# Experts of a mixture in turns of three column tiles, the third for further tokens from a fifth weight buffer

## The chip, the cores and the metric

The kernel runs on one core of one Trainium2 chip. The metric is the device time of one execution in microseconds, as the median over runs. Times inside an execution come from the hardware profiler; they count from the start of the span of that one execution.

## The reference

Two blocks follow each other on 256 tokens of width 1024, in f32. The part that matters here is the mixture of experts in the first block: 32 experts in four groups of eight, each with a gate and an up matrix of 1024 by 256 and a down matrix of 256 by 1024. A token takes the best group and in it the best two experts, so there are 512 pairs of token and expert.

```python
def hier_moe(h, w_group, b_group, w_expert, b_expert, w_gate_e, w_up_e, w_down_e):
    ...
    glob_idx = g_idx * EXPERTS_PER_GROUP + e_idx
    gates = jnp.sum(jax.nn.one_hot(glob_idx, N_EXPERTS, dtype=jnp.float32) * w[..., None],
                    axis=1).astype(h.dtype)
    y = jnp.zeros_like(h)
    for e in range(N_EXPERTS):
        a = jax.nn.silu(h @ w_gate_e[e]) * (h @ w_up_e[e])
        y = y + gates[:, e:e + 1] * (a @ w_down_e[e])
    return y
```

Before it stand the first block's attention and convolution, behind it the second block: two layers with two wide feed-forwards each, a recurrence in the first and a pooling in the second.

## The kernel before

The kernel is written out by hand, one program for each engine, and the programs meet at semaphores. Weights come on SyncE's DMA queue in the order of use. Where TensorE needs f32 precision at the fast rate, ScalarE and VectorE split operands into a rounded upper part and a lower part, and products are made of the parts. The experts' own products (gate and up, down) are plain f32; each of them shows as two matmul instructions in the trace.

Each expert has 64 slots in `SLOTS`, and a token goes into a slot by its rank among the tokens of the expert. VectorE writes a mask of tokens by slots for a *set* of eight experts (512 slots, `spread_set`, L1947): once as ones (`one_hot`) and once with the gate's value (`gated_hot`). TensorE then gathers: `choose` (L845) multiplies the tokens' upper and lower parts with the mask, for one chunk of 128 of the 1024 rows at a time, four products of 512 columns; ScalarE and VectorE copy the result to `chosen` (L1361, L2014).

The experts run in *pairs*, the two experts of a pair in the two 64-column halves of TensorE. There are 20 pairs: 16 for the 32 experts and four (`N_PAIRS`) for further tokens, if an expert has more than 64. `place_others` (L1973) computes on VectorE which expert each of the further blocks belongs to, and GpSimd loads those weights with an indirect transfer whose index is out of bounds for an unused block (L2407 to L2413). For the last set `spread_others` (L1999) writes the masks. The four pairs run through whether they hold tokens or not.

For each pair p TensorE's program (L945) goes: `gate_up(p)` (L861), 16 products of 512 columns for the two experts into bank 0; `turn_hot(p)` (L883), two transposes of the gated mask; `combine(p - 1)` (L920), 16 products that add the pair before to the tokens; `turn_hidden(p)` (L895); two chunks of `choose` for the next set, if there is one; and `down(p)` (L902), eight products into banks 2 and 3. VectorE (L2027) makes from the transposed mask a mask of ones and each slot's gate, the product of the two halves of the hidden rows (L2036), a chunk's copy, and the lower part of the block (L2049); ScalarE (L1371) makes the activation, the transposed hidden rows, the other chunk's copy and the upper part of the block (L1392).

The four weight buffers `expert_w` hold two pairs. `load_experts` (L397) loads each expert in three pieces of 1 MB on SyncE's queue, in order: the first waits until the gate and up products of the pair two before are done, the third until its down products are done. The weights of the next feed-forward use the same memory, and SyncE waits for the last two pairs before it loads them (L416 to L420).

Of the kernel before, what the change touches and what calls it, by code (L numbers as in the profile page):

```python
# [21 lines left out]
P = 128  # L22
T = 256
# [53 lines left out]
M_ROW = M_SLOT + SET  # L77
M_BLOCK = M_ROW + 1
M_END = M_BLOCK + 8
# [100 lines left out]
def build(nc, a, consts, out):  # L180

    ctx = ExitStack()
    with ctx:
# [108 lines left out]
        other_in = [signal(f"other_in{i}") for i in range(4)]  # L292
        expert_in = [[signal(f"expert_in{i}_{part}") for part in range(3)] for i in range(4)]
# [49 lines left out]
        hidden_t = [scratch(2 * P).rearrange("p (k n) -> p k n", k=2) for _ in range(2)]  # L343
# [12 lines left out]
        slot_gate = scratch(N_PAIRS)  # L356
        route_c = var[:, 0:NR]
        TURN_BANK = (5, 7, 6, 0)
        index_f = scratch(8)
        with nc.sbuf_tensor("index_i", [P, 8], I32) as index_i:  # L360
# [3 lines left out]
        slot_no = moe_c[:, M_SLOT:M_SLOT + SET]  # L364
        row_no = moe_c[:, M_ROW:M_ROW + 1]
        block_no = moe_c[:, M_BLOCK:M_BLOCK + 8]

        def expert_of(block):
            buffer = expert_w[block % 4]
            return (buffer[:, 0:2 * SLOT].rearrange("p (k n) -> p k n", k=KD),  # L370
                    buffer[:, 2 * SLOT:].rearrange("p (k n) -> p k n", k=2))
# [25 lines left out]
        def load_experts(L):  # L397
            for e in range(EXPERTS):
                p, b = e // 2, e % 4
                for part in range(3):  # L400
                    if e < 4 and part == 0:
                        L.wait_ge(w_used.sem, w_used.at(E["out", max(e, 1)]))
                    if p >= 2 and part == 0:
                        L.wait_ge(moe.pe.sem, moe.pe.at(("gate_up", p - 2)))
                    if p >= 2 and part == 2:
                        L.wait_ge(moe.pe.sem, moe.pe.at(("down", p - 2)))
                    L.dma_start(expert_w[b][:, part * SLOT:(part + 1) * SLOT],
                                a["experts"][e * P:(e + 1) * P, part * SLOT:(part + 1) * SLOT]
                                ).then_inc(expert_in[b][part].sem, expert_in[b][part].up(e, 16))

        def sync_program(L):
            L.dma_start(x_tok, a["x"].rearrange("(t p) d -> p t d", p=P)).then_inc(
                x_in.sem, x_in.up("x", 16))
            for i, (_, _, k, width, _) in enumerate(entries):
                j = i - N_RAW
                if i == E["ffn1_0", "unit", 0]:  # L416
                    load_experts(L)
                    L.wait_ge(moe.pe.sem, moe.pe.at(("down", N_PAIRS - 2)))
                if i == E["ffn1_0", "unit", 2]:
                    L.wait_ge(moe.pe.sem, moe.pe.at(("down", N_PAIRS - 1)))  # L420
# [20 lines left out]
        def tensor_program(T_):  # L441
# [403 lines left out]
            def choose(g, k, b):  # L845
# [11 lines left out]
            def before_pair(p, odd):  # L857
                return ("chosen", 0, KD - 2 + odd) if p == 0 else (
                    "chosen", (p - 1) // PER_SET + 1, 2 * ((p - 1) % PER_SET) + odd)

            def gate_up(p):  # L861
                g, c0 = p // PER_SET, p % PER_SET * 2 * SLOTS
                if p % PER_SET == 0:
                    T_.wait_ge(moe.dve.sem, moe.dve.at(("chosen", g, KD - 1)))
                if p <= PER_SET * LAST_SET:
                    T_.wait_ge(moe.act.sem, moe.act.at(before_pair(p, 0)))
                else:
                    T_.wait_ge(moe.act.sem, moe.act.at(("hidden_t", p - 1)))
                for k in range(KD):
                    if k % 4 == 0:  # L870
                        for b in (2 * p, 2 * p + 1):
                            arrived = (expert_in[b % 4][k // 4] if b < EXPERTS
# [1740 lines left out]
```

## Time and profile before

| what | value |
|---|---|
| median of 3 runs | 1605.71 us (1605.31 to 1606.97) |
| the profiled execution's own time | 1607.0 us |
| its span, first to last instruction | 1605.4 us |
| mean granted clock of TensorE | 0.941 |
| instructions | 22743 |
| bytes read from HBM | 337.24 MB |

A granted clock of 1.00 is TensorE's full 2.4 GHz, 0.50 is 1.2 GHz. In the timeline a line is a group of instructions of one kind that follow each other: its start, the time from there to the end of its last instruction, the engine, the kernel's line, what is written from what, and how many. PE is TensorE's matmuls, PEld its weight loads, DVE VectorE, ACT ScalarE, POOL GpSimd, SP SyncE. A matmul's end is modelled and overlaps the next one, so the distance between starts is the better measure. In brackets at the end of a line stands how long the engine was idle before it and who released it.

### The profile page before, as it was taken

How to read it: one execution, taken by the hardware profiler on the slowest of the kernel's cores; microseconds unless marked ns; L12 is line 12 of the kernel's file. 1: busy time of each engine (PE TensorE's matmuls, PEld its weight loads, DVE VectorE, ACT ScalarE, POOL GpSimd, SP SyncE). 2: the span in 40 equal slices, each digit the busy share in tenths (PEclk: the TensorE clock that was granted, in tenths of full speed). 3: DMA queues.
4: the chain of work that ended last, by engine and by line, in shares of the span. 5: the costliest groups of instructions: out<-in, count | busy, mean ns of one | idle time of the engine just before them, and what ended most of it. 6: DMA issues, size and time to landing. Idle time of an engine off the chain costs nothing.

```text
span 1605.4 us, 22743 instructions
## 1 busy us (share of the span) xinstructions
PE 1459.1 (91%) x9377; PEld 1146.4 (71%) x9377; DVE 924.3 (58%) x1416; ACT 680.1 (42%) x993; POOL 99.2 (6%) x119
## 2 busy tenths in 40 slices
PE   5797786999999989999895899999799998999995
PEld 3774546444444458888894888888788888888885
DVE  2524334331332157876775778876668866688663
ACT  2432341211111145554445555555455555555542
POOL 1001101000000110000000010000100004000001
PEclk7888868999999999999998899999899999999997
DMA  7341267599997045545722245545345554355520
GB/s 294 139 158 55 106 270 314 201 408 422 421 421 327 1 166 202 191 176 210 282 105 79 100 142 185 202 168 200 139 150 205 186 189 177 137 185 201 193 106 27
DMA packets 45579, 314.60 MB, mean 196 GB/s; under 512 B 7011, under 2 KB 7012, under 8 KB 8484
## 3 DMA queue, kind: packets, MB, share of 16 engines
q1 hardware_dynamic: 42464, 307.12, 50.3%
q10 hardware_dynamic: 1476, 4.61, 0.8%
q0 software_dynamic: 1536, 1.42, 0.3%
q8 instruction: 74, 1.21, 0.3%
q14 instruction: 29, 0.24, 0.0%
HBM read 337.24 MB, written 1.05 MB: 211 GB/s over the span
## 4 chain that ended last, share of the span: by engine, by line
PE 85%; DVE 6%; ACT 4%; DMA 2%; issue 1%; POOL 1%; ACTq 0%; POOLq 0%; DVEq 0%; SPq 0%
PE psum L471 31%; PE psum L472 16%; PE psum L877 9%; PE psum L913 4%; PE psum L444 4%; PE psum L446 3%; PE psum L445 3%; PE psum L926 2%; PE psum L853 2%; DVE w_lo L1608 1%; PE psum L662 1%; DMA raw<-in_stream 1%; PE psum L1053 1%; PE psum L541 1%; ACT w_hi L1162 1%
## 5 line engine op out<-in xcount | busy, mean ns | idle before, releaser
L471 PE MATMUL psum<-a_both,w_hi 128*128 128x512 f32 x1408 | 500.1, 400 | 8.2 <-DVE a_both L1655 8.2
L1608 DVE TENSOR_TENSOR w_lo<-raw,w_hi 128x2048 fp32r<-128x2048 f32 x168 | 381.9, 2286 | 135.3 <-ACT w_hi L1162 135.3
L472 PE MATMUL psum<-a_both,w_lo 128*128 128x256 f32 x1408 | 395.5, 281 | 0.0
L1162 ACT ACTIVATE w_hi<-raw 128x2048 fp32r<-128x2048 f32 x168 | 317.0, 1901 | 48.2 <-PE psum L446 45.2
L471 PEld LDWEIGHTS psum<-a_both,w_hi 128*128 128x128 f32 x1408 | 265.3, 188 | 74.6 <-issue 9.8
L472 PEld LDWEIGHTS psum<-a_both,w_lo 128*128 128x128 f32 x1408 | 266.8, 189 | 0.1
L471 PE MATMUL psum<-h_all,w_hi 128*128 128x512 f32 x704 | 244.6, 392 | 0.0
L444 PE MATMUL psum<-a_both,w_hi 128*128 128x256 f32 (+1 forms) x560 | 166.6, 298 | 48.4 <-issue 20.8
L472 PE MATMUL psum<-h_all,w_lo 128*128 128x256 f32 x704 | 196.8, 280 | 0.0
L445 PE MATMUL psum<-a_both,w_hi 128*128 128x256 f32 (+1 forms) x560 | 164.1, 293 | 0.0
L446 PE MATMUL psum<-a_both,w_lo 128*128 128x256 f32 (+1 forms) x560 | 163.9, 293 | 0.0
L471 PEld LDWEIGHTS psum<-h_all,w_hi 128*128 128x128 f32 x704 | 132.2, 188 | 29.2
L444 PEld LDWEIGHTS psum<-a_both,w_hi 128*128 128x128 f32 (+1 forms) x560 | 112.9, 202 | 51.1 <-issue 33.5
L877 PE MATMUL psum<-expert_w,arena 128*64 128x512 f32 x640 | 140.8, 592 | 0.8 <-DVE arena L2018 0.8
L472 PEld LDWEIGHTS psum<-h_all,w_lo 128*128 128x128 f32 x704 | 132.2, 188 | 0.0
L1425 ACT ACTIVATE h_all<-hid 128x256 fp32r<-128x256 f32 x88 | 36.8, 418 | 194.2 <-DVE hid L2122 194.2
L445 PEld LDWEIGHTS psum<-a_both,w_hi 128*128 128x128 f32 (+1 forms) x560 | 113.0, 202 | 0.1
L446 PEld LDWEIGHTS psum<-a_both,w_lo 128*128 128x128 f32 (+1 forms) x560 | 112.5, 201 | 0.1
L877 PEld LDWEIGHTS psum<-expert_w,arena 128*64 128x64 f32 x640 | 45.9, 137 | 92.0 <-issue 90.8
L2372 POOL TENSOR_TENSOR dense_squares<-dense_squares 128x256 f32<-128x256 f32 x63 | 51.6, 820 | 967.2 <-ACT dense_squares L1179 963.8
L2049 DVE SCALAR_TENSOR_TENSOR h_lo<-psum,arena,h_hi 128x512 fp32r<-128x512 f32 x40 | 28.2, 746 | 90.3 <-ACT h_hi L1392 90.3
L913 PE MATMUL psum<-expert_w,arena 128*64 128x512 f32 x320 | 73.1, 599 | 1.9 <-ACT arena L1380 1.9
(341 smaller groups left out, 1600.0 us busy)
## 6 DMA issues: line engine op xcount, KB each, us to landing
raw<-in_stream SPq DMA_DIRECT2D x191, 1024.0 KB, 4.8
expert_w<-in_experts SPq DMA_DIRECT2D x96, 1024.0 KB, 12.2
arena<-in_bands ACTq DMA_DIRECT2D x1, 3840.0 KB, 13.8
expert_w<-in_taps SPq DMA_DIRECT2D x1, 2048.0 KB, 7.8
arena<-in_x SPq DMA_DIRECT2D x1, 1024.0 KB, 6.1
out<-arena SPq DMA_DIRECT2D x2, 512.0 KB, 2.7
raw<-in_stream SPq DMA_DIRECT2D x1, 768.0 KB, 6.7
raw<-in_stream SPq DMA_DIRECT2D x1, 640.0 KB, 7.2
```

The source lines that it names most:

```text
L444: T_.matmul(dst, wh, xh, start=first, stop=False, skip_group_check=not check)
L445: T_.matmul(dst, wh, xl, start=False, stop=False, skip_group_check=not check)
L446: return T_.matmul(dst, wl, xh, start=False, stop=last, skip_group_check=not check)
L471: T_.matmul(bank[b][:, :], wh, x, start=first, stop=False, skip_group_check=True)
L472: return T_.matmul(bank[b][:, 0:T], wl, x[:, 0:T], start=False, stop=last, skip_group_check=True)
L853: last = T_.matmul(bank[b][:, :], x[:, t, k * P:(k + 1) * P], hot[:, t, :], start=n == 0 and t == 0, stop=n == 1 and t == TT - 1)
L877: last = T_.matmul(bank[0][n * SLOTS:(n + 1) * SLOTS, :], chosen[g % 2][:, k, c0 + n * SLOTS:c0 + (n + 1) * SLOTS], w[:, k, :], start=k == ...
L913: last = T_.matmul(bank[2 + half][n * SLOTS:(n + 1) * SLOTS, :], hidden_t[p % 2][:, k, n * SLOTS:(n + 1) * SLOTS], w[:, k, half * 512:(hal ...
L1162: S.activation(w_hi[n % N_SPLIT][:, 0:size], raw[i % N_RAW][:, 0:size], ACT.Copy).then_inc(hi_made.sem, hi_made.up(i))
L1425: S.activation(h_all[:, u, 0:T], h[:, 0, :], ACT.Copy).then_inc(st.act.sem, st.act.up(("hid_hi", u)))
L1608: V.tensor_tensor(w_lo[n][:, 0:size], raw[i % N_RAW][:, 0:size], w_hi[n][:, 0:size].bitcast(F32), ALU.subtract).then_inc(lo_made.sem, lo_m ...
L2372: G.tensor_tensor(sq[:, 0, :], sq[:, 0, :], sq[:, k, :], ALU.add).then_inc(st.pool.sem, st.pool.up((key, k)))
```

## The change

An expert has 32 slots instead of 64. There are 16 turns (`TURNS`) of up to three column tiles of 32: two tiles for the turn's two experts, and from turn 1 on a third for further tokens, from a fifth weight buffer `other_w`. Turn 0 has two tiles and is a set of its own (64 slots); after it a set is two turns, 192 slots, and the last set is turn 15 alone, 96 slots. So there are nine sets instead of five, and a turn gathers four chunks of a later set instead of two (turn 0 all eight of set 1). Two chunks share a bank, 256 columns apart, and the copies wait for both. The masks of the further tokens are made in `spread_set` with those of the experts. `place_others` counts up to seven further blocks an expert and places 15. At the beginning VectorE copies set 0's chunks ahead of `place_others`.

Gate and up rows and down rows of the experts are two arrays in HBM. An expert's weights come in two transfers, 2 MB and 1 MB; the first waits for the gate and up products of the turn two before, the second for its down products. GpSimd clears `other_w` once and issues two indirect transfers for each turn from 1 on: gate and up, which from turn 2 waits until the gate and up products of the turn before are done, and down, which waits for its down products. `gate_up(p)` waits at its head for all of its weights and for all copies of the turn before; `down(p)` waits for its own pieces. The loops of ScalarE and VectorE go over `TURNS` and use only as many partitions as the turn has slots.

The diff, cut to what the text speaks of:

```diff
-SLOTS = 64
+SLOTS = 32
 PER_BUFFER = 3 * SLOT
-N_PAIRS = EXPERTS // 2 + 4
-PER_SET = 4
-SETS = N_PAIRS // PER_SET
-LAST_SET = SETS - 1
-SET = 2 * PER_SET * SLOTS
+TURNS = EXPERTS // 2
+TURN = 3 * SLOTS
+SET = 2 * TURN
+LAST_SET = TURNS // 2
+OTHERS = TURNS - 1
+N_SLOT = SLOTS * TURNS
...
+        def set_of(p):
+            return (p + 1) // 2
...
+        def slots_of(p):
+            return TURN if p else 2 * SLOTS
...
+        def chunk_sum(g, k):
+            b = k // 2 if g == 0 else 4 + k // 2 if g == 1 else k % 4 // 2
+            return bank[b][:, k % 2 * T:k % 2 * T + width(g)]
...
         def load_experts(L):
...
-                for part in range(3):
+                for part, at in enumerate((slice(0, 2 * SLOT), slice(2 * SLOT, 3 * SLOT))):
                     if e < 4 and part == 0:
                         L.wait_ge(w_used.sem, w_used.at(E["out", max(e, 1)]))
-                    if p >= 2 and part == 0:
-                        L.wait_ge(moe.pe.sem, moe.pe.at(("gate_up", p - 2)))
-                    if p >= 2 and part == 2:
-                        L.wait_ge(moe.pe.sem, moe.pe.at(("down", p - 2)))
...
+                    if p >= 2:
+                        L.wait_ge(moe.pe.sem, moe.pe.at(("down" if part else "gate_up", p - 2)))
+                    rows_ = a["experts_down" if part else "experts_gate_up"]
+                    L.dma_start(expert_w[b][:, at], rows_[e * P:(e + 1) * P, :]).then_inc(
+                        expert_in[b][part].sem, expert_in[b][part].up(e, 16))
...
-                        last = T_.matmul(bank[b][:, :], x[:, t, k * P:(k + 1) * P], hot[:, t, :],
-                                         start=n == 0 and t == 0, stop=n == 1 and t == TT - 1)
+                        last = T_.matmul(chunk_sum(g, k), x[:, t, k * P:(k + 1) * P],
+                                         hot[:, t, 0:width(g)], start=n == 0 and t == 0,
+                                         stop=n == 1 and t == TT - 1)
...
             def gate_up(p):
-                g, c0 = p // PER_SET, p % PER_SET * 2 * SLOTS
-                if p % PER_SET == 0:
-                    T_.wait_ge(moe.dve.sem, moe.dve.at(("chosen", g, KD - 1)))
-                if p <= PER_SET * LAST_SET:
-                    T_.wait_ge(moe.act.sem, moe.act.at(before_pair(p, 0)))
-                else:
-                    T_.wait_ge(moe.act.sem, moe.act.at(("hidden_t", p - 1)))
+                g, c0 = set_of(p), first_slot(p)
+                T_.wait_ge(moe.act.sem, moe.act.at(last_chunk(p - 1, True)))
+                T_.wait_ge(moe.dve.sem, moe.dve.at(last_chunk(p - 1, False)))
                 for k in range(KD):
-                    if k % 4 == 0:
+                    if k == 0:
                         for b in (2 * p, 2 * p + 1):
...
+                    if k == 0 and p:
+                        T_.wait_ge(other_in[0].sem, other_in[0].at(p))
+                    for n, (w, _) in enumerate(weights_of(p)):
+                        at = slice(c0 + n * SLOTS, c0 + (n + 1) * SLOTS)
                         last = T_.matmul(bank[0][n * SLOTS:(n + 1) * SLOTS, :],
-                                         chosen[g % 2][:, k, c0 + n * SLOTS:c0 + (n + 1) * SLOTS],
-                                         w[:, k, :], start=k == 0, stop=k == KD - 1,
-                                         skip_group_check=True)
+                                         chosen[g % 2][:, k, at], w[:, k, :], start=k == 0,
+                                         stop=k == KD - 1, skip_group_check=True)
...
-            for p in range(N_PAIRS):
+            for p in range(TURNS):
                 gate_up(p)
                 turn_hot(p)
                 if p:
                     combine(p - 1)
                 turn_hidden(p)
-                g, k = p // PER_SET + 1, 2 * (p % PER_SET)
-                if g < SETS:
-                    T_.wait_ge(moe.dve.sem, moe.dve.at(("slot_gate", p)))
-                    choose(g, k + 1, 1)
-                    T_.wait_ge(moe.act.sem, moe.act.at(("hidden_t", p)))
-                    choose(g, k, 0)
+                T_.wait_ge(moe.dve.sem, moe.dve.at(("slot_gate", p)))
+                for k in chunks_of(p)[2:] + chunks_of(p)[0:2]:
+                    if k == chunks_of(p)[0]:
+                        T_.wait_ge(moe.act.sem, moe.act.at(("hidden_t", p)))
+                    choose(set_of(p) + 1, k)
                 down(p)
...
             spread_set(0)
+            for k in (2, 3, 6, 7):
+                copy_chosen(0, k)
             place_others()
-            for k in range(1, KD, 2):
-                copy_chosen(0, k, k % 4)
             spread_set(1)
...
-                if p % PER_SET == PER_SET - 1 and g + 1 < SETS:
-                    if g + 1 < LAST_SET:
-                        spread_set(g + 1)
-                    else:
-                        spread_others(g + 1)
+                if p % 2 == 0 and g < LAST_SET:
+                    spread_set(g + 1)
...
+            G.wait_ge(mix.pe.sem, mix.pe.at(("x", "sum")))
+            G.memset(other_w, 0.0).then_inc(moe.pool.sem, moe.pool.up("cleared"))
             G.wait_ge(moe.dve.sem, moe.dve.at("index"))
-            for b in range(EXPERTS, 2 * N_PAIRS):
-                G.wait_ge(moe.pe.sem, moe.pe.at(("down", b // 2 - 2)))
-                G.indirect_dma_start(
...
+            G.wait_ge(moe.pool.sem, moe.pool.at("cleared"))
+            for p in range(1, TURNS):
+                for part, (rows_, at) in enumerate((("experts_gate_up", slice(0, 2 * SLOT)),
+                                                    ("experts_down", slice(2 * SLOT, 3 * SLOT)))):
+                    if p >= 2:
+                        G.wait_ge(moe.pe.sem, moe.pe.at(("down" if part else "gate_up", p - 1)))
+                    G.indirect_dma_start(
+                        other_w[:, at], None, a[rows_],
+                        bass.IndirectOffsetOnAxis(ap=index_i[:, p - 1:p], axis=0),
+                        bounds_check=EXPERTS * P - 1, oob_is_err=False).then_inc(
+                        other_in[part].sem, other_in[part].up(p, 16))
```

## Rows read from the trace of the kernel before

**Rows 1.** The page: busy time of the engines, and the chain by line.

```profile
PE 1459.1 (91%) x9377; PEld 1146.4 (71%) x9377; DVE 924.3 (58%) x1416; ACT 680.1 (42%) x993; POOL 99.2 (6%) x119
...
PE psum L471 31%; PE psum L472 16%; PE psum L877 9%; PE psum L913 4%; PE psum L444 4%; PE psum L446 3%; PE psum L445 3%; PE psum L926 2%; PE psum L853 2%; DVE w_lo L1608 1%; PE psum L662 1%; DMA raw<-in_stream 1%; PE psum L1053 1%; PE psum L541 1%; ACT w_hi L1162 1%
```

**Rows 2.** Stretches: length; busy PE, PEld, DVE, ACT, POOL; clock; DMA share, GB/s.

```profile
281.00:283.00 2.00, 2.00 (x6) 1.52 (x6) 1.83 (x8) 0.29 (x1) 0.00 (x0) 0.50 0.02 8
...
480.00:500.00 20.00, 20.00 (x104) 8.88 (x102) 4.65 (x8) 3.99 (x7) 0.00 (x0) 1.00 1.01 420
...
540.00:560.00 20.00, 19.53 (x102) 7.91 (x100) 3.90 (x7) 3.30 (x6) 3.96 (x4) 1.00 0.01 0
```

**Rows 3.** Timeline of TensorE: turn 1, to the first products of turn 2.

```profile
305.29 7.04 PE L877 MATMUL psum<-expert_w,arena 128*64 128x512 f32 x32
312.26 0.44 PE L891 MATMUL psum<-cst,arena 128*128 128x128 f32 x2
312.45 0.36 PE L926 MATMUL psum<-a_both,h_hi 128*128 128x256 f32 x1
...
314.44 0.38 PE L898 MATMUL psum<-cst,hid 128*128 128x128 f32 x2
314.57 2.07 PE L853 MATMUL psum<-one_hot,a_both 128*128 128x512 f32 x8
316.58 3.65 PE L913 MATMUL psum<-expert_w,arena 128*64 128x512 f32 x16
...
320.06 7.04 PE L877 MATMUL psum<-expert_w,arena 128*64 128x512 f32 x32
```

**Rows 4.** Timeline of TensorE: the last turn, gate and up and down.

```profile
567.35 7.04 PE L877 MATMUL psum<-expert_w,arena 128*64 128x512 f32 x32
...
577.35 3.65 PE L913 MATMUL psum<-expert_w,arena 128*64 128x512 f32 x16 [0.47 <-ACT arena L1380]
```

**Rows 5.** Timeline of TensorE: four column tiles of 32 in an earlier stage.

```profile
148.83 1.92 PE L541 MATMUL psum<-raw,small 128*32 128x512 f32 x16 [0.59 <-ACT hid L1276]
```

**Rows 6.** Timeline of TensorE: narrow products ahead of the expert stage.

```profile
260.25 0.53 PE L818 MATMUL psum<-w_route,normed 128*128 128x36 f32 x4
...
260.87 0.53 PE L818 MATMUL psum<-w_route,normed 128*128 128x36 f32 x4
...
275.43 0.61 PE L834 MATMUL psum<-arena 128*128 128x32 f32 x2 [9.28 <-DVE arena L1930]
275.85 0.62 PE L835 MATMUL psum<-arena,ones 128*128 128x32 f32 x2
```

**Rows 7.** Timeline of GpSimd and VectorE around the beginning of the stage.

```profile
261.47 0.73 POOL L2372 TENSOR_TENSOR arena<-arena 128x256 f32<-128x256 f32 x1 [4.14 <-ACT arena L1179]
...
281.79 0.17 DVE L1974 TENSOR_SCALAR arena<-arena 128x32 f32<-128x32 f32 x1
282.00 0.42 DVE L1976 SCALAR_TENSOR_TENSOR arena<-arena 128x32 f32<-128x32 f32 x2
...
282.94 0.43 DVE L1981 TENSOR_TENSOR arena<-arena 128x256 f32<-128x256 f32 x1
...
290.82 1.28 DVE L1954 TENSOR_TENSOR arena<-arena 128x512 f32<-128x512 f32 x2
...
292.87 1.30 DVE L1968 TENSOR_TENSOR arena<-arena 128x512 f32<-128x512 f32 x2
298.45 0.43 DVE L2031 TENSOR_SCALAR a_both<-psum 128x256 fp32r<-128x256 f32 x1 [4.29 <-PE psum L891]
```

**Rows 8.** DMA issues (KB each, median us to landing), and a stretch as in rows 2.

```profile
expert_w<-in_experts SPq DMA_DIRECT2D x96, 1024.0 KB, 12.2
...
arena<-in_moe_constants POOLq DMA_DIRECT2D x1, 324.5 KB, 7.5
...
expert_w<-in_experts,index_i POOLq DMA_INDIRECT x8, 2.1
...
214.70:218.50 3.80, 2.91 (x24) 1.26 (x24) 0.00 (x0) 2.35 (x6) 0.73 (x2) 0.85 1.00 423
```

More of the change, by code:

```diff
@@ L291, in build @@
         moe_c_in, means_in = signal("moe_c_in"), signal("means_in")
-        other_in = [signal(f"other_in{i}") for i in range(4)]
-        expert_in = [[signal(f"expert_in{i}_{part}") for part in range(3)] for i in range(4)]
+        other_in = [signal(f"other_in_{part}") for part in ("gate_up", "down")]
+        expert_in = [[signal(f"expert_in{i}_{part}") for part in range(2)] for i in range(4)]
         ones_made = signal("ones_made")
@@ L363, in build, with turns_of, first_slot, width @@
         upper = moe_c[:, M_UPPER:M_UPPER + P]
-        slot_no = moe_c[:, M_SLOT:M_SLOT + SET]
+        slot_no = moe_c[:, M_SLOT:M_SLOT + N_SLOT]
         row_no = moe_c[:, M_ROW:M_ROW + 1]
[L366 to L371, printed above, removed]
+        block_no = moe_c[:, M_BLOCK:M_BLOCK + TURNS]
+        def set_of(p):
+            return (p + 1) // 2
+        def turns_of(g):
+            return [p for p in (2 * g - 1, 2 * g) if 0 <= p < TURNS]
+        def slots_of(p):
+            return TURN if p else 2 * SLOTS
+        def first_slot(p):
+            return (p - 1) % 2 * TURN if p else 0
+        def width(g):
+            return sum(slots_of(p) for p in turns_of(g))
+        def chunk_sum(g, k):
+            b = k // 2 if g == 0 else 4 + k // 2 if g == 1 else k % 4 // 2
+            return bank[b][:, k % 2 * T:k % 2 * T + width(g)]
+        def on_scalar(k):
+            return k % 4 < 2
+        def chunks_of(p):
+            return [] if set_of(p) == LAST_SET else list(range(KD)) if p == 0 else [
+                4 * ((p - 1) % 2) + n for n in range(4)]
+        def last_chunk(p, mine):
+            g = set_of(p) + 1 if p >= 0 else 0
+            return "chosen", g, [k for k in (chunks_of(p) if p >= 0 else range(KD))
+                                 if on_scalar(k) == mine][-1]
+        def weights_of(p):
+            found = []
+            for w in (expert_w[2 * p % 4], expert_w[(2 * p + 1) % 4], other_w):
+                found.append((w[:, 0:2 * SLOT].rearrange("p (k n) -> p k n", k=KD),
+                              w[:, 2 * SLOT:].rearrange("p (k n) -> p k n", k=2)))
+            return found[0:slots_of(p) // SLOTS]
         spot[0] = 0
@@ new lines, in spread_set @@
+                if g:
+                    slots = slot_no[:, 2 * SLOTS * (g - 1):2 * SLOTS * (g - 1) + SLOTS * n].rearrange(
+                        "p (c n) -> p c n", c=n)
+                    others = [gated[:, t, 0:w].rearrange("p (c m) -> p c m", c=n)[:, :, 2 * SLOTS:]
+                              for t in range(TT)]
+                    second = [spare[:, t, 0:SLOTS * n].rearrange("p (c n) -> p c n", c=n)
+                              for t in range(TT)]
+                    for t in range(TT):
+                        V.tensor_scalar(others[t], slots, spot1[:, t, :], gate1[:, t, :],
+                                        ALU.is_equal, ALU.mult).then_inc(d.sem, d.up())
+                        V.tensor_scalar(second[t], slots, spot2[:, t, :], gate2[:, t, :],
+                                        ALU.is_equal, ALU.mult).then_inc(d.sem, d.up())
+                    V.wait_ge(d.sem, d.n)
+                    for t in range(TT):
+                        V.tensor_tensor(others[t], others[t], second[t], ALU.add).then_inc(
+                            d.sem, d.up(("gated", g)))
+                    V.wait_ge(d.sem, d.n)
+                    if g >= 2:
+                        V.wait_ge(moe.pe.sem, moe.pe.at(("chosen", g - 2, KD - 1)))
+                    V.tensor_scalar(hot[:, :, 0:w], gated[:, :, 0:w], 0.0, None,
+                                    ALU.is_gt).then_inc(d.sem, d.up(("hot", g)))
@@ L1973, in place_others @@
             def place_others():
                 step(V.tensor_scalar(m_e, count, float(SLOTS), None, ALU.is_gt))
-                for n in (2, 3):
+                for n in range(2, T // SLOTS):
                     step(V.scalar_tensor_tensor(m_e, count, float(n * SLOTS), m_e, ALU.is_gt,
@@ L2599 @@
     packed = {"vectors": vectors, "stream": stream_rows(inputs),
[L2600 removed]
+              **expert_rows(inputs), "moe_constants": moe_constants(),
               "bands": band_rows(inputs), "window_means": window_means(), "taps": tap_rows(inputs),
```

219 lines of the change are left out of this document (97 added, 122 removed).

## The prediction

> **What bounds the kernel now.** The page comes first: TensorE is busy in 91% of the span, and in the chain of waits its lines lead, the expert products (L877, L913) with 13% of the span [rows 1]. The stretches come next, since the diff touches only the expert stage. In each stretch of it TensorE is busy nearly all the time at the full granted clock; the DMA engines are full in the middle (share 1.01, 420 GB/s), idle (8 GB/s) when the first gathering starts, and idle again in the last turns, which load nothing [rows 2]. So TensorE sets the end of this stage and DMA is right behind it: two experts are six pieces of 128 by 2048 f32 (L407), 6.29 MB, which at 420 GB/s take 15.0 us, against a turn of 14.77 us. The timeline of one turn [rows 3] shows that nothing else waits: gate and up 6.97 us, transposes 0.19, combining 1.99, transposes 0.13, gathering for a later set 2.01, down 3.48; from one L877 group to the next 320.06 - 305.29 = 14.77. The last set gathers nothing: its last turn is 567.35 to 581.00, 13.65 us [rows 4]. Turns 1 to 19 take 581.00 - 305.29 = 275.7 us.
>
> **The change, part by part.** Four turns go: 16 remain. Turn 0 has two tiles, turns 1 to 15 three. From the start of gate and up of turn 1 the new stage takes 14 T + 13.65, T being the new turn.
>
> *Tiles.* A turn now has 24 gate-and-up products and 12 down products instead of 16 and 8; each is two instructions, on 32 columns instead of 64. Two 64-column tiles run 32 instructions in 7.04 us [rows 3]: 16 steps of about 0.43 us. The trace has four 32-column tiles elsewhere: 16 instructions of L541, four to a step, in 1.92 us [rows 5], which is four steps of 0.43 us and one drain of about 0.2. So a step costs the same with two tiles and with four, and I take the third tile at nothing; the upper bound is a step and a half, +3.5 us for gate and up and +1.7 for down.
>
> The Trainium skill speaks against a free tile: in "TensorE: Matmul & The Clock Gate", Part 3, three 32-column tiles gained 2.38 times, not 3. As an estimate from that page, 3/2.38 makes these products 1.26 times as long, 2.7 us a turn, and the end would be near 1594.
>
> *Gathering.* Eight products of 512 columns a turn become sixteen of 192 (chunks of 128 rows, four a turn instead of two, for sets half as many turns long). The narrow form is not in the trace. Its nearest neighbour is L926, same kind of operands, 256 columns: 16 in 1.99 us, 0.124 each [rows 3]. From below: instructions with 36 moving columns on 128 stationary ones (L818, L825) still take (260.87 - 260.25)/6 = 0.103 us [rows 6], so width hardly matters there. From above: if operands of this kind lost their speed below 256 columns and cost what plain f32 does, a product of 512 columns is two steps of 0.43 us [rows 3, 5], so 192 columns cost 0.33. I take 0.124, the nearest row: 16 times 0.124 is 1.99 against 2.01. TensorE alone then gives T = 14.75, the low end 14.4.
>
> *Weights.* Bytes per expert are the same in two transfers instead of three. Gate and up now wait for all 2 MB; a turn's second expert is issued after down of turn p-2, 4.2 MB or 10 us at 420 GB/s, and is needed a whole turn later, so this wait is covered by some 5 us. If DMA paced the turn, T would be 15.0.
>
> *The fifth buffer.* The reference's routing of these inputs gives one expert 41 tokens and none of the others more than 32. So one further block is really loaded, for turn 1: 3.15 MB, 7.5 us, beside the first turn, where DMA now has little to do [rows 2]. The other 14 turns issue two transfers each from GpSimd that find no valid row and move nothing. Before, eight such transfers landed 2.1 us after issue, on idle DMA engines [rows 8]. Now they meet full ones, and gate and up of every turn waits for the first of the two. It may be issued only when gate and up of the turn before is done. It has the rest of that turn, 14.75 - 7.0 = 7.8 us, less about 1 us until GpSimd issues it. The bounds are 2.1 us (hidden, T stays 14.75) and, for a transfer behind the whole weight stream, the SP queue's own median, 12.2 [rows 8]. The row in between is nearest: the constants, 324.5 KB on the same GpSimd queue under a full DMA (423 GB/s), landed after 7.5 us [rows 8], which would make T = 7.0 + 1.0 + 7.5 = 15.5. Those carried data, these carry none, so I take T = 15.1, between DMA's own pace and that. The second transfer has the 11 us until down and is covered. What waits behind GpSimd's new waits is nothing before the feed-forward squares.
>
> *VectorE within a turn.* Spreading a set comes every second turn instead of every fourth, some 11 instructions on 64 to 384 columns, about 4 us. It runs in the 7 us of gate and up, where VectorE is mostly idle today (4.65 us busy in 20 [rows 2]). Cost nothing; without that cover it would delay the transposes of L891.
>
> *The beginning.* Set 0 is 64 slots wide instead of 512. Its mask is ready about 1.3 us sooner, at 279.2 by my count; the granted clock is then at its low level, 0.50 [rows 2], where a narrow instruction on 128 stationary columns costs (275.85 - 275.43)/2 = 0.21 us (L834) [rows 6], and about 0.11 once the clock has risen. So the 32 products end near 285.5, and gate and up runs 286 to 293. VectorE is now late: place_others comes after the copies, at 286, and is longer. It was 281.79 to about 286.25, 4.45 us [rows 7]; four more comparisons at 0.21 and twice the width in the two wide ones (0.43 the first of them) add 1.5, so it ends near 291.9. Spreading set 1 took 290.82 to 294.17 [rows 7] and costs about the same with more but narrower instructions: 295.3. The three instructions before the transposes of the hidden rows (0.43 the first [rows 7], about 1.1 together) end at 296.4, the transposes at 296.7, gathering of set 1 (all eight chunks, 32 times 0.124) at 300.7, down at 304.2: turn 1 begins 1.1 us sooner than 305.29. Bounds: 3 us sooner, or 4 later if the clock rises only after gate and up of turn 0. GpSimd's clearing of the buffer is 24 KB a partition; at its rate of 0.73 us for 256 columns [rows 7] at most 17.5 us from 266, before the index is there at about 290.
>
> *The tail.* Raw weights of the feed-forward are still issued after down of the last turn but one, and land before they are needed as now: no change.
>
> **Sum.** 14 times 15.1 + 13.65 = 225.0 us against 275.7: -50.7; the beginning -1.1; together -51.8. The profiled execution's span is 1605.4 in a time of 1607.0, the runs' median 1605.7, 1.3 below that time. 1605.7 - 51.8 = **1554**. Own range: T from 14.4 to 15.6 and the beginning from -3 to +4 give 1541 to 1566; T is surer to lie above 14.6, so 1545 to 1566.
>
> **Rivals.** *Narrow gathering loses its speed.* 0.33 us a product: T = 14.77 - 2.01 + 5.2 = 18.0 in 12 turns, 15.4 in the two that gather the 96-column set, +6.5 at the beginning: 12 times 18.0 + 2 times 15.4 + 13.65 = 260.5, -15.2 - 1.1 + 6.5, so 1596. For it: no such product under 256 columns stands in the trace. Against it: nothing but the smooth rows on either side.
>
> *Slower: the empty transfers wait behind the weight stream.* Place: the wait at the head of gate and up. At the SP queue's median T = 7.0 + 1.0 + 12.2 = 20.2; 14 times 20.2 + 13.65 = 296.5, +20.8 - 1.1, so 1625. It turns into a loss once T passes (275.7 + 1.1 - 13.65)/14 = 18.8, a landing of 10.8 us. For it: DMA is full, and a weight transfer now brings 16 KB to a partition instead of 8. Against it: the constants' 7.5 us, and once TensorE waits, DMA catches up and runs empty. The Trainium skill ("DMA: Bandwidth & Descriptors", Queues, rings and completion order) has each engine take turns between queues packet by packet, by which an empty transfer would not wait for the whole stream; the 7.5 us agree with that.
>
> *The tiles do not all run together* (the change does not do what it says). At a step and a half T = 14.75 + 5.2 = 20.0 and the last turn 18.9: 298.9, 1628; half of that price gives 1590. Against it: [rows 5].
>
> **How the numbers follow.** Forecast 0.74, narrow gathering 0.13, late empty transfers 0.08, tiles 0.05 (0.01 faster, 0.02 same, 0.02 slower). Faster by over 0.2% (3.2 us, about what a measurement of this kernel can tell from no change): 0.74 + 0.13 + 0.01 = 0.88; same 0.02; slower 0.08 + 0.02 = 0.10. The range goes from 1545 to 1598 to take in narrow gathering; it leaves out the slower cases and the tails, some 0.17.
>
> **What would show it.** Right: L877 groups of 48 instructions still near 7.0 us and 15.1 us apart; 16 gathering products in about 2 us; DMA at 420 GB/s to the end of the stage; idle time before gate and up under 0.5 us. Wrong: gathering products 0.3 us apart (first rival); TensorE idle before L877, put down to a GpSimd transfer (second); L877 groups of 10 us (third); DMA below 400 GB/s without a wait for a buffer.

## The result, and the profile after

The changed kernel takes 1588.72 us (median of 4 runs, 1577.95 to 1591.76), the kernel before beside it 1606.13 (1605.31 to 1606.97): a ratio of 0.988 [0.983, 0.9929], 17.4 us less, where 51.8 were forecast. The profiled execution took 1591.76 us with a span of 1590.5.

Most of what the prediction counted on came. The timeline of TensorE in the changed kernel, over one turn (here and below L907 is gate and up, L939 down, L889 gathering):

```profile
397.15 0.62 PE L907 MATMUL psum<-expert_w,arena 128*32 128x512 f32 x2 [1.87 <-DMA arena<-in_experts_gate_up,index_i]
...
404.16 0.42 PE L916 MATMUL psum<-cst,arena 128*96 128x128 f32 x2
...
406.45 2.01 PE L889 MATMUL psum<-one_hot,a_both 128*128 128x192 f32 x16
408.39 0.62 PE L939 MATMUL psum<-expert_w,arena 128*32 128x512 f32 x2
...
414.16 0.62 PE L907 MATMUL psum<-expert_w,arena 128*32 128x512 f32 x2 [2.13 <-DMA arena<-in_experts_gate_up,index_i]
```

Gate and up with three tiles takes 7.0 us (404.16 - 397.15), as with two [rows 3]; sixteen narrow gathering products take 2.0; down, of which the last pair starts at 411.42, is done near 412. But the next turn begins only at 414.16: 17.01 us after the last one. In brackets stands who was waited for: the transfer for the fifth buffer, which moves nothing. Over the stage (the page's row of L907, busy and mean ns of one, then idle time; the stretch 320 to 500 with the columns of [rows 2]; DMA issues from 310 to 500 as in [rows 8]):

```profile
PE 1418.4 (89%) x9593; PEld 1131.0 (71%) x9593; DVE 921.4 (58%) x1482; ACT 669.4 (42%) x993; POOL 126.2 (8%) x142
...
L907 PE MATMUL psum<-expert_w,arena 128*32 128x512 f32 x512 | 121.1, 628 | 26.9 <-DMA arena<-in_experts_gate_up,index_i 19.7
```

```profile
320.00:500.00 180.00, 157.92 (x1109) 76.78 (x1107) 46.59 (x129) 29.04 (x64) 20.68 (x21) 0.97 0.92 369
```

```profile
expert_w<-in_experts_gate_up SPq DMA_DIRECT2D x23, 2048.0 KB, 10.3
expert_w<-in_experts_down SPq DMA_DIRECT2D x23, 1024.0 KB, 11.4
arena<-in_experts_gate_up,index_i POOLq DMA_INDIRECT x11, 9.0
arena<-in_experts_down,index_i POOLq DMA_INDIRECT x11, 10.6
```

An empty gate-and-up transfer, one that finds no valid row, lands 9.0 us after issue (the median). TensorE is no longer busy throughout as in [rows 2], and DMA is not full either: 369 GB/s. The first products of turns 1 and 15:

```profile
308.04 0.62 PE L907 MATMUL psum<-arena 128*32 128x512 f32 x1
...
549.99 0.60 PE L907 MATMUL psum<-expert_w,arena 128*32 128x512 f32 x2
```

From the one to the other the mean turn is 241.95 / 14 = 17.28 us. (The product at 308.04 is the third tile's and runs beside the end of turn 0's down; the other two tiles follow at 308.88.)

A part of that is the clock. In four of these turns gate and up took 8.5 to 8.8 us instead of 7.1, after idle times of TensorE of 2.2 to 3.0 us; after another of 2.9 us it did not. One such turn, and a full one (columns as above, the clock in the third place from the end):

```profile
447.94:456.73 8.79, 8.79 (x49) 2.84 (x50) 2.54 (x12) 0.00 (x0) 0.00 (x0) 0.81 1.01 424
...
430.87:437.96 7.09, 7.09 (x49) 2.44 (x50) 0.41 (x1) 0.00 (x0) 0.00 (x0) 1.00 1.01 423
```

Both stretches are full of products; the first ran at a mean granted clock of 0.81, between the two levels, and took 1.70 us longer. Four times 1.7 is 6.8 us.

The beginning went wrong too. The timelines of GpSimd, VectorE and TensorE ahead of the stage:

```profile
266.50 5.22 POOL L2443 MEMSET arena<- 128x6144 f32 x1 [4.02 <-PE psum L560]
```

```profile
267.10 0.16 DVE L1652 TENSOR_TENSOR vec<-vec 128x2 f32<-128x2 f32 x1
267.30 0.16 DVE L1654 TENSOR_TENSOR vec<-vec 128x2 f32<-128x2 f32 x1
267.50 4.25 DVE L1656 TENSOR_SCALAR vec<-vec 128x2 f32<-128x2 f32 x1
```

```profile
279.79 0.61 PE L870 MATMUL psum<-arena 128*128 128x32 f32 x2 [13.36 <-DVE arena L1955]
```

An instruction on two columns takes 4.25 us and ends with GpSimd's clearing of the fifth buffer (266.50 + 5.22 = 271.72). VectorE's chain behind it is late by as much, and the products of the ranks come at 279.79 instead of 275.43 [rows 6].

### The profile page after: what moved, and what is told of

It is laid out like the page before. It is cut to its first block, busy times and chain, and to the rows that moved or that the text cites. A ratio compares the mean times of both kernels' runs of the same rounds, so it can differ in the third digit from the quotient of the medians.

```text
span 1590.5 us, 23247 instructions
## 1 busy us (share of the span) xinstructions
PE 1418.4 (89%) x9593; PEld 1131.0 (71%) x9593; DVE 921.4 (58%) x1482; ACT 669.4 (42%) x993; POOL 126.2 (8%) x142
## 3 DMA queue, kind: packets, MB, share of 16 engines
HBM read 359.26 MB, written 1.05 MB: 227 GB/s over the span
## 4 chain that ended last, share of the span: by engine, by line
PE 79%; DMA 7%; DVE 7%; ACT 4%; issue 2%; POOL 1%; ACTq 0%; POOLq 0%; DVEq 0%
PE psum L507 31%; PE psum L508 16%; PE psum L907 8%; DMA arena<-in_experts_gate_up,index_i 6%; PE psum L480 4%; PE psum L481 3%; PE psum L482 3%; PE psum L577 2%; DVE w_lo L1633 2%; PE psum L698 2%; PE psum L1074 1%; PE psum L889 1%; ACT w_hi L1183 1%; DMA raw<-in_stream 1%; PE psum L939 1%
## 5 line engine op out<-in xcount | busy, mean ns | idle before, releaser
L907 PE MATMUL psum<-expert_w,arena 128*32 128x512 f32 x512 | 121.1, 628 | 26.9 <-DMA arena<-in_experts_gate_up,index_i 19.7
L907 PE MATMUL psum<-arena 128*32 128x512 f32 x240 | 112.6, 624 | 0.0
L907 PEld LDWEIGHTS psum<-expert_w,arena 128*32 128x32 f32 x512 | 35.7, 115 | 108.0 <-issue 86.4
L2134 DVE TENSOR_TENSOR hid<-psum,hid 128x512 f32<-128x512 f32 x88 | 60.8, 691 | 5.2
## 6 DMA issues: line engine op xcount, KB each, us to landing
arena<-in_bands ACTq DMA_DIRECT2D x1, 3840.0 KB, 13.6
```

Source lines behind the costliest of these rows:

```text
L907: last = T_.matmul(bank[0][n * SLOTS:(n + 1) * SLOTS, :], chosen[g % 2][:, k, at], w[:, k, :], start=k == 0, stop=k == KD - 1, skip_group_ ...
L2134: V.tensor_tensor(h, psum[:, b:b + 2, 0:T], h, ALU.add).then_inc(d.sem, d.up(("added", u)))
```

## The experiments

Every run was compared with the kernel before on the same chip; the last column has the ratio of the two medians with its 95% interval. "Turn" is the mean from turn 1 to turn 15 in the run's profile, "landing" the median of the empty gate-and-up transfers.

| run | landing, us | turn, us | median, us | ratio to before |
|---|---|---|---|---|
| the change | 9.0 | 17.28 | 1588.7 | 0.988 [0.983, 0.9929] |
| e1_no_empty | none | 14.89 | 1555.1 | 0.966 [0.964, 0.9679] |
| e2_clear_late | 8.8 | 17.05 | 1584.0 | 0.9852 [0.9834, 0.9871] |
| e3_both | none | 14.85 | 1550.8 | 0.963 [0.9614, 0.9646] |
| e4_1mb | 7.8 | 15.99 | 1570.6 | 0.976 [0.9744, 0.9777] |
| e5_empty_first | 8.8 | 17.26 | 1585.1 | 0.986 [0.9833, 0.9888] |
| e6_first_late | 8.7 | 17.07 | 1582.1 | 0.9837 [0.9809, 0.9864] |
| e7_first_late_1mb | 7.8 | 16.40 | 1573.4 | 0.9771 [0.9736, 0.9806] |
| e8_no_down_empty | 9.0 | 17.42 | 1587.5 | 0.9872 [0.9838, 0.9905] |
| e9_16_rows | 5.6 | 14.86 | 1555.0 | 0.967 [0.9652, 0.9689] |
| e13_64_rows | 8.0 | 15.87 | 1570.7, one run | |
| e10_512k | 6.3 | 15.57 | 1566.5 | 0.9739 [0.9723, 0.9756] |
| e11_late_512k | 6.3 | 15.57 | 1558.7 | 0.9701 [0.9674, 0.9729] |

**Is it the empty transfers, and is it the clearing?** Three runs: without the transfers of turns 2 to 15, with the clearing behind the gating, and with both.

```diff
-            for p in range(1, TURNS):
+            for p in range(1, 2):
...
-                        T_.wait_ge(other_in[0].sem, other_in[0].at(p))
+                        T_.wait_ge(other_in[0].sem, other_in[0].at(1))
```

```diff
+            G.wait_ge(moe.dve.sem, moe.dve.at(("gated", 0)))
             G.memset(other_w, 0.0).then_inc(moe.pool.sem, moe.pool.up("cleared"))
```

> Leaves out the 28 transfers of further blocks after the first two (which alone carry rows with these inputs); turns 2 to 15 multiply with what turn 1 left in the fifth buffer. Theory A, gate and up waits for the empty transfer (median landing 9.0 us): the wait before L907 goes, the idle gaps that lower the clock go with it, and the turn falls from 17.3 us on average to TensorE's own 14.7 or the stream's 15.0; 14 turns give 32 to 36 us, so 1553 to 1557 against the changed kernel's 1588.7. Theory B, the weight stream itself has become slower (6.29 MB in 17.3 us is 364 GB/s) because of the 16 KB rows or of the third reader: the turn stays near 17 us, the time within 5 us of 1589, and the waits before L907 are put down to the SP queue's transfers.

> GpSimd clears the fifth buffer only after VectorE has made set 0's masks. Theory C, the clearing stands in VectorE's way (one instruction on 128x2, L1656, took 4.25 us while it ran): L1656 takes 0.17 us again, the rank products (L870) start near 275.7 instead of 279.8, turn 1 begins near 304 instead of 308.0, and the time falls by about 4 us if the turns stay as they are. Rival: VectorE meets the clearing later instead, in place_others, and nothing is gained; then one instruction behind L2024 shows some us. The turns vary by more than this between runs (1578 to 1592), so the profile's start of turn 1 decides.

> e1 and e2 together. Theories A and C: their gains add, 1549 to 1553, that is the forecast of the prediction. Theory B: about 4 us below the changed kernel, 1585.

Without the empty transfers the turns stand back to back, 14.67 to 14.69 us from turn 3 to 12, at the full clock and with full DMA engines. The stretch 320 to 500 of that run:

```profile
320.00:500.00 180.00, 179.09 (x1319) 86.98 (x1320) 53.12 (x151) 33.03 (x74) 0.00 (x0) 1.00 1.01 425
```

With the waits went the falls of the clock, and all but 0.9 us of the waits that the changed kernel's trace had put down to VectorE and ScalarE. TensorE's waits in the changed kernel, 320 to 500 (us in total, times, longest):

```profile
PE psum L907 <- DMA arena<-in_experts_gate_up,index_i: 12.9, 7, 2.6
PE psum L907 <- DVE arena L1998: 3.0, 1, 3.0
PE psum L907 <- DVE h_lo L2088: 2.2, 1, 2.2
PE psum L907 <- ACT h_hi L1416: 1.3, 1, 1.3
```

The last three name instructions that ended in the microsecond before; without the transfers the same instructions delay nothing, the spreading of a set (L1998) among them. The 0.9 us that stay stand ahead of turn 13, at 486.07, and a weight transfer issued at 470.91 had landed after 14.9 us, at 485.8: there the stream itself is late.

With the clearing late the held instruction is short again (VectorE and GpSimd in that run):

```profile
264.98 0.17 DVE L1656 TENSOR_SCALAR vec<-vec 128x2 f32<-128x2 f32 x1
```

```profile
277.44 5.22 POOL L2444 MEMSET arena<- 128x6144 f32 x1 [17.48 <-DVE arena L1998]
```

The clearing takes the same 5.22 us, now where VectorE has nothing of the kind to do, and no VectorE instruction is held. TensorE in the run with both edits:

```profile
275.43 0.61 PE L870 MATMUL psum<-arena 128*128 128x32 f32 x2 [9.29 <-DVE arena L1955]
...
286.84 8.88 PE L907 MATMUL psum<-expert_w,arena 128*32 128x512 f32 x32 [0.61 <-issue]
...
303.85 0.62 PE L907 MATMUL psum<-arena 128*32 128x512 f32 x1
```

TensorE's idle time ahead of the products of the ranks is 9.29 us again, as in the kernel before (9.28 [rows 6]), against 13.36 with the change: 4.07 us less. Turn 1 starts at 303.85, where the prediction had 304.2. So both causes are shown, and between the medians the gains add: 33.7 and 4.8 us alone, 38.0 together. For the clearing the idle time is the proof: the runs of one kernel differ by more than 4.8 us. Still, in all four pairs of the table that differ in the clearing alone the run with the late clearing is faster (by 4.8, 4.3, 2.9 and 7.8 us).

**Do the weights in front of them hold the empty transfers up?** Gate and up of an expert in two transfers of 1 MB, so 8 KB to a partition instead of 16:

```diff
-                for part, at in enumerate((slice(0, 2 * SLOT), slice(2 * SLOT, 3 * SLOT))):
+                for piece, at in enumerate(slice(n * SLOT, (n + 1) * SLOT) for n in range(3)):
+                    part = piece // 2
```

> Gate and up of an expert in two transfers of 1 MB (8 KB to a partition instead of 16), all else as in the changed kernel. Theory A with taking turns by rows: an empty transfer's 9 small packets an engine alternate with packets of half the length, the median landing falls from 9.0 to about 6 us, most of the wait goes, turn 15.2 to 15.8, time 1560 to 1570. Theory A without it (the landing is set by the bytes that were issued before it): landing stays near 9 us and the time near 1589. Theory B with long rows as its cause: the DMA rate returns to 420 GB/s and the turn to 15 although landings stay long.

It gave back 18 us: the landing fell to 7.8, and no gate and up after turn 0 ran at the lower clock. The landing fell less than expected (about 6), and the turn, 15.99, lies just above the expected range. The size of the weights' pieces matters, though the empty transfers are on another queue. Then the order: SyncE holds the first piece of each pair until the empty transfer that was released with it has landed.

```diff
+                    if p >= 2 and e % 2 == 0 and part == 0:
+                        L.wait_ge(other_in[0].sem, other_in[0].at(p - 1))
```

> SyncE holds the first weight transfer of each later pair until the empty gate-and-up transfer, released by the same event, has landed. If the empty transfers are late because their packets take turns with those of a full weight stream (my theory), they now meet only what is left of the stream, and land 3 to 5 us after issue instead of 9.0; the turn is 15.0 to 15.5 us and the time near 1560. Rival: holding the stream back leaves the DMA engines idle for 3 to 5 us a turn, TensorE then waits for the weights instead, the turn stays at 17 us or above and the time near 1589 or above.

> The kernel with the held stream, and the clearing of the buffer put behind the gating on VectorE. The two are in different stretches: by my theory their gains add, 4 us more than the held stream alone, near 1556; turn 1 starts 43 to 44 us after the first product of the routing, as in the run with the late clearing alone. Rival (the stream is the bound): 1585 or above.

> As before, with gate and up of an expert in two transfers of 1 MB. If packet size still matters once the empty transfer is ahead, a landing shrinks a little more, turn 14.8 to 15.2, 1552 to 1556. If the empty transfer no longer meets any of the stream, the size does nothing and the time equals that of the run before it within 2 us. Rival (the stream is the bound): no better than 1570.

All three missed. The landing stayed at 8.8 with the hold alone. What SyncE's queue waited for from 300 to 540 (us in total, times, longest), its issues in one turn, and the stretch before them:

```profile
SPq L444 <- DMA arena<-in_experts_gate_up,index_i: 193.7, 13, 16.4
```

```profile
440.87 0.33 SPq L446 DMA_DIRECT2D expert_w<-in_experts_gate_up  x1
441.24 0.43 SPq L446 DMA_DIRECT2D expert_w<-in_experts_down  x1
441.72 0.43 SPq L446 DMA_DIRECT2D expert_w<-in_experts_gate_up  x1
442.19 0.99 SPq L446 DMA_DIRECT2D expert_w<-in_experts_down  x1
```

```profile
439.90:441.50 1.60, 0.56 (x6) 0.31 (x9) 1.56 (x6) 0.00 (x0) 0.19 (x1) 1.00 0.15 46
```

The hold let the DMA engines run dry (0.15 busy), and then a whole pair, 6.3 MB or 15 us of stream, was issued at once; the next empty transfer, at 448.8, still met a full queue. My expectation had left that out. The run tells order from size: with the hold too, 8 KB pieces were better than 16 (1573.4 against 1582.1).

**Does the second empty transfer delay the first?**

```diff
+                    if p >= 2 and part:
+                        continue
```

> Only the empty gate-and-up transfers are issued for turns 2 to 15; their down transfers are left out, so the run loads no further down block for these turns. If the down transfers of the turn before, queued ahead on GpSimd, delay the gate-and-up ones, the landing falls from 9.0 to 5 to 7 us and the time to about 1575. If each empty transfer is slowed by the weight stream alone, the landing stays at about 9, the wait ahead of gate and up stays at 2 to 3 us a turn, and the time at 1584 to 1590.

```profile
arena<-in_experts_gate_up,index_i POOLq DMA_INDIRECT x11, 9.0
```

It doesn't: landing 9.0, turn 17.42. What slows the first transfer is the weight stream, not the second.

**What an empty transfer is.** The packets in the changed kernel tell. GpSimd issues an empty transfer at 405.03; q1 is SyncE's queue, q0 GpSimd's, here in the stretches 406.7 to 409.2 and 409.2 to 413.6 (packets, MB, share of 16 engines):

```profile
405.03 0.98 POOL L2451 DMA_INDIRECT arena<-in_experts_gate_up,index_i  x1 [7.95 <-PE psum L916]
```

```profile
q1 hardware_dynamic: 85, 1.05, 102.9%
```

```profile
q1 hardware_dynamic: 93, 1.20, 71.4%
q0 software_dynamic: 144, 0.00, 1.8%
```

Up to 409.2, 4.2 us after issue, none of its packets has run; then come 144, one for each of the 128 rows and 16 more, nine for each of the 16 DMA engines if they are spread evenly. They need 1.8% of the engines' time and are spread over 4 us. While the weight stream is full, the two queues take turns one for one. From 409.3 to 411.7, and in the run with 4 KB to a partition (below) from 347.1 to 348.3:

```profile
q1 hardware_dynamic: 63, 1.02, 99.0%
q0 software_dynamic: 65, 0.00, 1.5%
```

```profile
q1 hardware_dynamic: 129, 0.47, 99.2%
q0 software_dynamic: 129, 0.00, 6.5%
```

(15 of the 129 on q1 are small ones too.) In the changed kernel the stream runs short behind 411.7, at 34% of the engines up to 413.6, and 77 packets of the empty transfer pass in that time. A DMA engine moves 424 / 16 = 26.5 GB/s, so a weight packet of 16 KB holds it for 0.62 us, of 8 KB for 0.31. If each small packet waits for one weight packet, the landing is 4.2 + 9 x 0.62 = 9.8 us while gate-and-up weights pass, 4.2 + 9 x 0.31 = 7.0 while down weights pass, and in between where both do or where the stream runs short; the 9.0 lies in between. The last runs take that apart: fewer rows, and smaller weight packets.

```diff
+                    n = P if p == 1 else 16
                     G.indirect_dma_start(
-                        other_w[:, at], None, a[rows_],
-                        bass.IndirectOffsetOnAxis(ap=index_i[:, p - 1:p], axis=0),
+                        other_w[0:n, at], None, a[rows_],
+                        bass.IndirectOffsetOnAxis(ap=index_i[0:n, p - 1:p], axis=0),
```

```diff
-                for part, at in enumerate((slice(0, 2 * SLOT), slice(2 * SLOT, 3 * SLOT))):
+                for piece in range(6):
+                    part = piece // 4
+                    at = slice(piece * SLOT // 2, (piece + 1) * SLOT // 2)
```

> The two transfers of each of turns 2 to 15 cover 16 of the 128 rows, so further blocks of these turns would not be loaded whole. With 16 rows it is 32 packets, two for an engine: landing 4.2 + 2 x 0.61 = 5.4 us, under the 6.9 that a turn hides (14.68 - 7.09 less 0.7 until the issue); turns of 14.7 to 14.8 us, about 1557. Rival: a transfer's cost under load does not depend on its rows (a fixed wait in the queue): landing 9, about 1588. If the 16 rows all fall to a few DMA engines, the landing also stays near 9; the packets would show that.

> As the run with 16 rows, with 64: 80 packets, five for an engine. 4.2 + 5 x 0.61 = 7.3 us where only 16 KB packets pass, less where 8 KB ones do: landing 6.2 to 7.3, turns of 14.7 to 15.3 us, 1556 to 1567. Rival (no dependence on rows): landing 9, about 1588.

> All weights of an expert in six transfers of 512 KB, 4 KB to a partition; the empty transfers as in the change, 128 rows. If each of nine packets waits for one weight packet, now 4 KB: landing 4.2 + 9 x 0.16 = 5.6 us, hidden; the turn 14.7 to 15.0, unless small packets slow the stream: 1555 to 1562, against 1570.6 with 8 KB and 1588.7 with 16 KB. Rival: what 8 KB gained came from something else (fewer clock falls, an earlier first half), and 4 KB gains nothing more: 1568 or above.

> The run with 4 KB to a partition, and the clearing of the buffer put behind the gating. This loses none of the change's function. By my theory the gains add: 4 to 5 us below the run with 4 KB alone, 1550 to 1557, as short as the run with no empty transfers and the late clearing (1550.8) within 5 us. Rival: the stream is slower in small packets and paces the turn, so that the late start gives nothing back: equal to the run with 4 KB alone.

With 16 rows, DMA issues from 310 to 500, TensorE's waits and the stretch from 320 to 500, and two starts of gate and up:

```profile
arena<-in_experts_gate_up,index_i POOLq DMA_INDIRECT x13, 5.6
arena<-in_experts_down,index_i POOLq DMA_INDIRECT x13, 6.1
```

```profile
PE psum L907 <- DMA expert_w<-in_experts_gate_up: 0.7, 1, 0.7
```

```profile
320.00:500.00 180.00, 179.26 (x1317) 87.22 (x1314) 53.96 (x152) 32.30 (x72) 22.08 (x25) 1.00 1.01 423
```

```profile
406.52 0.60 PE L907 MATMUL psum<-expert_w,arena 128*32 128x512 f32 x2
...
421.20 0.60 PE L907 MATMUL psum<-expert_w,arena 128*32 128x512 f32 x2
```

The same number of transfers under the same stream costs nothing when each has two packets for an engine instead of nine: turns of 14.68 us, and only the stream itself is late, once. The time, 1555.0, is that of the run without them. With 64 rows and 16 KB the landing was 8.0 (7.3 counted), with 128 rows and 8 KB 7.8 (7.0), with 128 rows and 4 KB 6.3 (5.7): the order is right, each some 0.2 to 0.8 us above the count. With 64 rows landing and time (one run) lie above what was expected. The 4.2 us ahead of the first packet are no part of this: they were 4.0 to 4.7 us beside the stream in all of these runs, whatever the rows and the size of a weight packet, and 1.6 us for the last transfer of the changed kernel (at 543.2), which meets idle engines.

With 4 KB the empty transfers are hidden, but the time missed its expectation by 4.5 us. TensorE's waits and the same stretch of that run:

```profile
PE psum L910 <- DMA expert_w<-in_experts_gate_up: 5.7, 9, 1.3
```

```profile
320.00:500.00 180.00, 172.82 (x1257) 85.70 (x1252) 52.54 (x148) 31.39 (x69) 23.66 (x24) 1.00 1.03 405
```

What is late now is the stream: the engines are full, but move 405 GB/s instead of 425. A pair of 6.29 MB takes 15.5 us, which is the turn (15.57). That price was in the expectation only as a proviso. With the clearing late as well it is 1558.7, above the 1550 to 1557 expected, since the stream's price stays, with a ratio of 0.9701 [0.9674, 0.9729]: of the versions that load every block they should, the fastest, 30 us under the change and 51 under the kernel before it ran beside (1609.3).

## Why the prediction was right or wrong

**Tiles and gathering**: right. The third tile is free (7.0 us for 48 instructions), 16 narrow products take 2.01 us, and without the empty transfers the turn is 14.68 where TensorE alone was put at 14.75. The rivals on tiles and on narrow gathering are refuted by these rows.

**Weights**: right in that two transfers of 2 and 1 MB cost nothing by themselves; with the empty transfers gone the stream keeps 425 GB/s, 14.8 us a pair, and first makes TensorE wait ahead of turn 13 or 14. The cover of some 5 us was not there: in the run without empty transfers the second expert's gate and up issued at 426.86 landed after 13.6 us, where 10 were counted, 0.5 us before turn 10 began at 440.95.

**The fifth buffer** is the step that failed. The mechanism and its place were right: TensorE idles ahead of gate and up for a transfer without data, issued 7.9 us into the turn (405.03 - 397.15), where 7.0 + 1.0 was counted. The term mis-sized was the landing. T = 15.1 means 7.1 us, less than the constants' 7.5 [rows 8], with the reason that these transfers carry no data. It measured 9.0. Its lack of data does not make such a transfer quick: each of its nine packets an engine stands behind a weight packet, and this change doubled the gate-and-up weight packet to 16 KB at the same time. The prediction named the 16 KB under its slower rival and gave them no price in T. The constants' row was read as an upper bound for something lighter, when nothing in it said how many packets it had or what size it waited for. The Trainium skill ("DMA: Bandwidth & Descriptors", Queues, rings and completion order) says that an engine takes turns between queues packet by packet, and the prediction took from it that an empty transfer need not wait for the whole stream. The rows agree that it doesn't; but a turn has a price, and it is paid once for every row. The page also has an engine drain several descriptors in its turn; here the cost followed the single row (9.0, 8.0 and 5.6 us with 128, 64 and 16 rows), and the packets of the two queues alternated one for one (65 to 63, 129 to 129).

On the turns: 14 x (17.28 - 15.1) = 30.5 us, of which some 6.8 are the clock's falls, which the prediction did not count with a TensorE that waits. The rival that the empty transfers make the kernel slower needed a landing of 10.8 us; at 9.0 it stayed short of that.

**The beginning**: the order of steps was right, the clearing was not free. Costed at nothing because it ends before GpSimd's index is needed, it held VectorE's chain instead, by 4.1 us; turn 1 started 3.8 us later than forecast (308.04 against 304.2). The prediction looked at who waits for GpSimd and not at who runs beside it. The Trainium skill ("SBUF — State Buffer", Who interferes with whom) has the rule: GpSimd and a VectorE instruction in a two-port mode, a tensor-scalar among them, exclude each other for a whole instruction, while one with two inputs in SBUF meets only a GpSimd instruction that reads. The trace agrees on both: the TENSOR_SCALAR was held to the end of the clearing, the TENSOR_TENSORs at 267.10 and 267.30 took 0.16. That turn 1 starts at 303.85 with the late clearing, so near the forecast, is in part luck: gate and up of turn 0 took 8.88 us, at a mean granted clock of 0.79, where 7 were counted, and the third tile's first product, which counts as the start, runs 0.85 us ahead of the other two tiles'.

**Sum**: -51.8 + 30.5 + 3.8 = -17.5, and the end of the last down came 17.4 us sooner (563.6 against 581.0). That the medians differ by 17.4 too is in part luck: the spans of the two profiled runs differ by 14.9, since what lies behind the last down, where the kernels are alike, took 1024.4 us before and 1026.9 after; over all runs it took 1021 to 1027. In the prediction's own range one bound was added up wrongly, T = 14.4 with a beginning of -3 gives 1542 and not 1541; nothing rests on it.

## What to carry to other kernels

A transfer that moves nothing isn't free beside a full stream: count its rows per DMA engine, charge each with one packet of the stream on top of the time to the first packet (some 4 us here), then choose rows and packet size together, since packets of 4 KB cost the stream some 5%. Before work is laid on an idle engine, look at what the engine that shares memory with it does in that stretch, and not only at who waits for the result. Where TensorE was never idle and starts to wait, count its clock too: here the falls added some 6.8 us to 26.9 us of idle time.

## What the runs showed of the hardware

- The profile's HBM figure counts blocks that aren't moved: 359.26 MB with the change, 315.22 without its 28 empty transfers, 344.58 without the 14 for down. 44.04 MB is 14 times 3.15 MB, though the bytes of all DMA packets of the two runs differ by 0.02 MB; their number differs by 4032, 28 times 144. The 337.24 MB of the kernel before likewise hold its eight unused blocks: the run without empty transfers counts one block, which it loads, and 315.22 + 7 x 3.146 = 337.24.
